# Expert weights of a grouped MoE loaded eight neighbouring rows to a partition, with the gathered rows turned by every eighth column

### Which function is being tuned?

```
D_MODEL = 1024; N_EXPERTS = 16; TOP_K = 2; D_FF_EXPERT = 512

def expert_block(args):            # xb: rows routed to expert e
    xb, e = args
    hdn = jax.nn.silu(xb @ w_gate[e]) * (xb @ w_up[e])
    return hdn @ w_down[e]
```

### Which lines change?

Two lines differ. In `load_gate_up`, the rows of the weights are laid on the partitions in another order: partition p takes the eight neighbouring rows 8p to 8p+7 and piece `c` is row 8p+c, where before piece `c` was row c*128+p. Each of the four DMAs still moves 1 MB, four pieces of it. The four pieces of a partition now lie beside each other in DRAM, so that each partition receives one run of 8 KB instead of four runs of 2 KB at a distance of 128 rows.

The channels of the tokens have to follow. In `turn_x`, piece `c` is now every eighth column of `X`, beginning with column `c` (`D` is 1024, `KC` is 8). The stationary operand of each transpose still has 128 columns, which lie 32 bytes apart where they lay 4 bytes apart. Everything behind it is as it was: `xTh` and `xTl` have the same shapes, and the same number of instructions runs on each engine.

```
@@ -1470,7 +1470,7 @@
     half = keep.raw_gu.shape[2] // 2
     for k, w in enumerate((w_gate, w_up)):
-        src = w.rearrange("(c p) n -> p c n", p=P)
+        src = w.rearrange("(p c) n -> p c n", p=P)
         for q in range(2):
             c = slice(q * half, (q + 1) * half)
             engine.dma_start(keep.raw_gu[:, k, c], src[:, c]).then_inc(keep.gu_in, 16)
@@ -2329,7 +2329,7 @@
                 n, per = ROWS[k], KC // PARTS[k]
                 for c in range(KC):
                     ins = pe.transpose(xT_at[k][c // per][:, (c % per) * n:(c % per + 1) * n],
-                                       X[0:n, k, c * P:(c + 1) * P], keep.ident[0:n, 0:n])
+                                       X[0:n, k, c:D:KC], keep.ident[0:n, 0:n])
                 ins.then_inc(x_ps[k], 1)
```

### Where does the old version spend its time?

The page is one execution under the profiler, slowest core; times in us unless marked ns, Lnnn a source line. Parts: engine busy times, 40 slices in busy tenths (PEclk is TensorE's granted clock), DMA queues, the critical chain, the costliest instruction groups (busy, mean ns, idle before and its releaser), DMA issues. The chain is left out here.

```text
span 1660.3 us, 24919 instructions
## 1 busy us (share of the span) xinstructions
PE 1600.5 (96%) x9446; PEld 1387.7 (84%) x9446; DVE 1084.1 (65%) x1838; ACT 662.7 (40%) x936; POOL 340.3 (20%) x270
## 2 busy tenths in 40 slices
PE   8999999999999999999999579999999999999994
PEld 6888888888888888888888479999999999999993
DVE  4536867647767468676477766664676667666776
ACT  3224424144333243251442434443555455545552
POOL 2100015100044000071000012212232333232333
PEclk9999999999999999999999879999999999999997
DMA  7422335322535322444225436665777777777762
GB/s 243 147 82 77 134 120 203 103 81 98 178 104 176 102 77 93 161 165 140 76 77 200 177 124 205 214 213 154 237 252 251 227 239 250 248 226 240 250 212 99
DMA packets 119350, 276.28 MB, mean 166 GB/s; under 512 B 15632, under 2 KB 17808, under 8 KB 118720
## 3 DMA queue, kind: packets, MB, share of 16 engines
q1 hardware_dynamic: 92544, 187.63, 33.0%
q0 software_dynamic: 26112, 84.95, 17.1%
q10 hardware_dynamic: 576, 2.10, 0.3%
HBM read 229.66 MB, written 48.40 MB: 167 GB/s over the span
## 5 line engine op out<-in xcount | busy, mean ns | idle before, releaser
L1279 PE MATMUL mix_acc<-kept_xT,mix_w_high 128*128 128x512 f32 x640 | 256.8, 401 | 2.9 <-DVE mix_w_low L1093 2.9
L1281 PE MATMUL mix_acc<-kept_xT,mix_w_low 128*128 128x512 f32 x640 | 251.2, 393 | 0.0
L1280 PE MATMUL mix_acc<-kept_xT,mix_w_high 128*128 128x512 f32 x640 | 250.3, 391 | 0.0
L937 DVE TENSOR_TENSOR mix_w_low<-mix_w_raw,mix_w_high 128x2048 fp32r<-128x2048 f32 x71 | 164.3, 2313 | 107.2 <-ACT mix_w_high L750 107.0
L750 ACT ACTIVATE mix_w_high<-mix_w_raw 128x2048 fp32r<-128x2048 f32 x71 | 135.9, 1915 | 233.1 <-PE mix_acc L1281 233.1
L1940 DVE TENSOR_TENSOR moe_gate_up_low<-kept_w_gate_up_raw,moe_gate_up_high 128x2048 fp32r<-128x2048 f32 x64 | 146.6, 2290 | 75.3 <-ACT moe_gate_up_high L1789 75.2
L2313 PE MATMUL moe_gate_psum<-moe_xT_high,moe_gate_up_high 128*128 128x288 f32 x512 | 154.7, 302 | 1.4 <-DVE moe_xT_low L1965 1.4
L2315 PE MATMUL moe_up_psum<-moe_xT_high,moe_gate_up_low 128*128 128x288 f32 x512 | 152.3, 297 | 0.0
L2314 PE MATMUL moe_gate_psum<-moe_xT_low,moe_gate_up_high 128*128 128x288 f32 x512 | 152.0, 297 | 0.0
L2314 PE MATMUL moe_up_psum<-moe_xT_low,moe_gate_up_high 128*128 128x288 f32 x512 | 151.9, 297 | 0.0
L2313 PE MATMUL moe_up_psum<-moe_xT_high,moe_gate_up_high 128*128 128x288 f32 x512 | 151.7, 296 | 0.0
(11 more groups left out here) (482 smaller groups left out, 3396.6 us busy)
## 6 DMA issues: line engine op xcount, KB each, us to landing
mix_w_raw<-in_w_in SPq DMA_DIRECT2D x56, 1024.0 KB, 5.2
kept_w_gate_up_raw<-in_w_gate SPq DMA_DIRECT2D x32, 1024.0 KB
kept_w_gate_up_raw<-in_w_up SPq DMA_DIRECT2D x32, 1024.0 KB
queries_keys_or_down_raw<-in_w_down SPq DMA_DIRECT2D x32, 1024.0 KB, 9.6
mix_w_raw<-in_w_out SPq DMA_DIRECT2D x16, 1024.0 KB, 5.0
kept_conv_or_residual<-in_x POOLq DMA_DIRECT2D x16, 512.0 KB, 5.5
mix_x_rows<-in_x POOLq DMA_DIRECT2D x12, 512.0 KB, 4.4
x<-kept_conv_or_residual POOLq DMA_DIRECT2D x12, 512.0 KB, 2.9
```

Source lines behind the costliest of these rows:

```text
L937: dve.tensor_tensor(wl[:, stage % 2], raw[:, stage % 2], wh[:, stage % 2].bitcast(F32), ALU.subtract).then_inc(split_l, 1)
L1279: pe.matmul(out, ah, bh, start=first, stop=False)
L1280: pe.matmul(out, ah, bl, start=False, stop=False)
L1281: return pe.matmul(out, al, bh, start=False, stop=last)
```

### What were the times without the change?

| | |
|---|---|
| Median of 3 runs | 1663.07 us |
| Lowest and highest run | 1660.44 and 1663.07 us |
| Span of the profiled execution | 1660.3 us |
| TensorE matmuls busy, share of the span | 96% |
| TensorE weight loads busy | 84% |
| VectorE, ScalarE, GpSimd busy | 65%, 40%, 20% |
| HBM traffic | 229.66 MB read, 48.40 MB written |

### Faster or slower?

About level: a run takes 0.45% more time than it did.

| | before | after |
|---|---|---|
| Median of 5 runs | 1663.07 us | 1669.16 us |
| Lowest and highest | 1660.44 and 1663.52 us | 1667.39 and 1671.03 us |
| Span of the profiled execution | 1660.3 us | 1668.0 us |

The ratio of after to before is 1.0045, with a 95% interval from 1.0033 to 1.0058: slower by 6.1 us in the medians. The profiled execution of after took 1669.87 us, 1.9 us more than its span. One of the 23 executions of the kernel before that stand beside x5 to x8 took 1801.90 us at a mean granted clock of 0.84, and the ratios leave it out.

A forecast was written before the change was run, and what follows sets the result against it. The prediction took TensorE alone to bound the experts. Terms of 6.5, 0.6, 0.9 and 0.4 us made 8.4 us over the 1663.07 us median, forecast 1671.5 us; 1660 to 1722 us held 0.87, the likeliest case 1668 to 1676 us.

The forecast's parts named there:

- The bound: Experts between 1050 and 1600 us: bound by TensorE alone, busy 550.00 of 550.00 us, with no wait for gate or up weights.
- The DMA side: Gate and up weight loads: 8 KB runs land some 0.8 us sooner, worth 0.0 us because nobody waits.
- The far bound: Weight loads: if 8 KB runs land as the trace's broadcasts do, four in a row come 14.8 us later.
- The load at half speed: Weight loads of the transposes: middle of three bounds, 198 ns in all instead of 140; chance 0.42.
- The cover: Turns of tiles A and B: matmuls of 128 columns still cover the slower load; 0 to 1.8 us, taken as 0.6.
- The sum: All turns on TensorE: U 6.5 and 0.9, A and B 0.6, expert 0 0.4, together 8.4 us.
- the likeliest case: Transposes' loads at half speed: 1671.5 us, own range 1668 to 1676 us; chance 0.42.
- Free: Transposes' loads: the step costs nothing, loads keep 140 ns and the kernel stays at 1663 us; chance 0.28.
- Quarter speed: Transposes' loads: 314 ns each, tiles A and B lose their cover, 56.7 us more, 1720 us; chance 0.17.
- A fall of the clock at each expert: Quarter-speed turns make TensorE's clock fall at each expert, 64 us on top, 1784 us; chance 0.06.
- Late loads: Weight loads land 14.8 us later, past 3.8 us of cover; 15 experts wait 11 us each, 1828 us; chance 0.03.
- Faster: TensorE's waits: an unlisted weight wait or the 4.3 us for gathered rows shrinks, at best 1658.8 us; chance 0.04.

The follow-up runs named there:

- x5: Only tile U turned by every eighth column, tiles A, B and weights as in the kernel before: 1666.37 us against 1663.61, ratio 1.0020.
- x8: Kernel before with moving operands of gate and up read with floats 32 bytes apart: 2004.36 us beside a median of 1663.61.
- x2: Kernel before with only the weights changed to 8 KB runs, turns still taking neighbouring columns: 1662.06 us, ratio 0.9995.
- x1: Kernel before with only the turns changed to every eighth column, weights in their old order: 1667.50 us against 1662.85, ratio 1.0030.
- x7: Kernel before with stationary operands of gate and up read with floats 32 bytes apart: 1996.64 us beside a median of 1663.61.
- x6: Only tiles A and B turned by every eighth column, the rest as in the kernel before: 1663.77 us, ratio 1.0006.
- x12: Changed kernel with expert 3's 32 list matmuls spread, two behind every third matmul of its third quarter: 1668.54 us, ratio 1.0036 to the kernel before.
- x11: Kernel before with expert 3's 32 list matmuls spread, two behind every third matmul of its third quarter: 1661.79 us, ratio 0.9999.

### Why the prediction came out as it did

**The bound.** It held. TensorE was busy 550 of 550 us before and after, and x2, at 0.9995 [0.9986, 1.0004], shows nobody who pays or gains by the landing of the weights.

**The DMA side.** The value of 0.0 us held, with x2 at 0.9995. The loads were expected to land 0.8 us sooner (the prediction's own 10.7 less 10.0 gives 0.7); the expert shown has about 0.7 us (19.2 less 18.5). Read in stretches of half a us, the share goes under one half for good 19.5 us after the issue before and in x1, and 18.5 us after it in the changed kernel and in x2. So about 1 us goes with the longer runs and not with the turns, in the one expert read. The far bound, 14.8 us later from the broadcasts of the earlier trace rows, was far off, as was said of that neighbour.

**The load at half speed.** Forecast 198 ns, measured 191 for A and 197 for U. This is the step on which everything rested and for which the trace had no row. The rows used as neighbours, the ordinary loads at 190 ns, led to the right number for a reason that x7 takes away: an ordinary load is not at a limit that a turn's load was lowered to, since a step slows it as well, to 338 ns. The middle value was right, but why it should be the middle was not known, and in that the prediction was lucky. Why a step slows a load at all is still open; the runs give its size only.

**The cover.** It held nearly: A and B stay at the matmul's pace, and x6 prices them at 0.08 us an expert, 1.2 us in all. The sum had 0.6. The turns themselves show about 0.03 us of the 0.08 in their rows; the rest lies somewhere in the matmuls behind them, and no run says why.

**The sum.** It forecast 8.4 us: 6.5 + 0.9 for U, 0.6 for A and B, 0.4 for expert 0. Measured by the trace: 16 x 0.40 = 6.4 for U, 16 x 0.08 = 1.2 for A and B, together 7.6 us. The term that was mis-sized is U's. Eight loads in a row have seven paces between them, and the last load's extra length is the first load's term again: 7 x (0.110 - 0.061) + 0.06 = 0.40 us, where the sum took 8 x 0.051 + 0.058 = 0.47. That is 1.0 us too much in all. The 0.4 us for expert 0 at the lower clock was not separated by any run. The spans differ by 7.7 us, the medians by 6.1 and those of x12 and x11 by 6.75, where 8.4 was forecast. That the 7.7 us of the spans meet the 7.6 of the turns is partly luck: 1.6 us of them pass before the issue of the second expert's loads, where the clock fell earlier, 5.0 from there to the last issue, with 1.6 us given back at expert 3, and 1.1 behind it. The time of 1669.16 us lies 2.3 us under the 1671.5 forecast, within the likeliest case's own range of 1668 to 1676 us.

**What the sum left out.** The clock. The prediction used the fall at the list matmuls only as a warning for a rival. It did not see that the same stretch makes up to 3.1 us of the time and differs between kernels: of the 3.1 us, the profiled execution of the changed kernel paid half as much as that of before, and so gave back 1.6 us of what its turns cost. Nor did it count with the stretch before the experts, where the clock moves the time by up to 2.5 us.

**The rivals.** Free: refuted by the 191 and 197 ns. Quarter speed: refuted, 314 ns were needed. A fall of the clock at each expert: none between 1150 and 1500 us in the changed kernel. Late loads: refuted by x2 and by the changed profile, where the loads land sooner. Faster: no wait of TensorE shrank by more than 0.1 us.

**The pages.** "Advanced Engine Details and Errata", SBUF Cachelines, of the Trainium skill warns of a penalty where each access hits another line of 16 bytes. The direction is right here, with 197 ns for 137. Its condition, two hits on a line, is not what TensorE's loads showed: at a step of two floats they took 208 ns. There the measurement decides. The figure of 1.73 ns a column for hopping sources in "Vector Engine (DVE) Microarchitecture Reference", Measured stream behaviour on trn2, of the Trainium skill, by an estimate beside the rival of 1720 us, did not carry over to the turn's load, which took 0.9 ns a column.

### What carries over to other kernels?

Before a weight's layout is bent to make its DMA runs longer, ask whether anybody waits for the DMA; here nobody did, and the bill went to the engine that bounds the kernel. In these runs a step in an operand of TensorE slowed its reading by a factor of two or somewhat more (turns at steps of 2, 3, 4 and 8 floats, ordinary loads at 8, the moving side at 2 and 8). It is nearly free where the other operand's columns take longer anyway (128 f32 columns over a turn's load), dear where few columns move (32 of them), and ruinous under the main products (20% here). And where a kernel holds stretches in which the clock may fall, as a row of small matmuls here, compare two versions by the distance between like instructions in steady state before trusting a difference of 3 us.

### What did the runs show of the hardware that had not been expected?

- A turn's load of f32 takes 137 to 140 ns with neighbouring columns, 208 (U's) at a step of 2 floats, 205 at 3, 216 at 4 and 197 at 8. Size of the step matters little, and 8 is the best of the four.
- An ordinary load of 128 columns goes from 190 to 338 ns at a step of 8, more than twice as long in its columns (0.84 to 2.0 ns each), while the moving side goes from 297 to 424 ns for 288 columns at a step of 8, and to 437 at 2.
- The clock's fall behind the same 32 matmuls with few moving columns was long in one profile, about half as long in another and absent in a third: 47.83, 46.70 and 45.11 us for the same expert. The two pairs of kernels with the same instructions on TensorE agreed within 0.03 us.
